# High and low code columns in one stationary tile, a term-ordered first FFN unit, and scores ahead of the span product in block 2

### What is the reference?

```python
x = x + 0.5 * swiglu(rmsnorm(x, ffn1_norm), wg, wu, wd)        # FF = 2816
x = x + mixing(rmsnorm(x, mix_norm)) @ w_out
x = x + 0.5 * swiglu(rmsnorm(x, ffn2_norm), wg, wu, wd)
# block 1 mixing: neighbourhood attention + gated linear attention, whose gates come from
#   gf_code, gb_code = h @ w_in[:, 3072:3104]     (16 + 16 columns, the "codes")
#   log_gf = log_sigmoid(gf_code @ w_gate_f + b_gate_f) / 16, the same backwards
# block 2 mixing: forgetting attention (ff = h @ 4 columns, a forget bias, a cumulative sum),
#   dilated attention with a partial rotation of q and k, and an HGRN2 recurrence
```

### What was edited?

Four parts. (1) The code weights lie in one tile `code_st`: high columns and low columns side by side (64 columns a chunk in block 1, 100 in block 2 with the low ones from column 64). Two products a chunk replace three. Block 1 adds the two parts by doubled rows of the gate weights; block 2 adds them on DVE. POOL clears the tile at the start. (2) In the first two units PE takes high by high first, then low activations, then low weights, half by half; the warm-up loop behind the first turn is 6 instead of 12; ACT and DVE take the third and fourth quarter of the activations between the halves of unit 1. (3) In block 2's slots the scores, and the rotation, stand ahead of the span step. (4) The host arrays follow.

```diff
@@ sbuf
-        code_hi = sb("code_hi", [P, KC * CODES], F32R)
-        code_lo = sb("code_lo", [P, KC * CODES], F32R)
+        code_st = sb("code_st", [P, KC * CODES_ST], F32R)
...
@@ gpsimd
             pool.memset(fbias[:, :], 0.0).then_inc(const_set, 1)
+            pool.memset(code_st[:, :].bitcast(F32), 0.0).then_inc(code_cleared, 1)
@@ enter
-                    spin(ident, (1, 12)[i])
+                    spin(ident, (1, 6)[i])
+            def first_terms(banks, u, term, kk, k):
+                for t in range(2):
+                    tok = slice(t * P, (t + 1) * P)
+                    a, w = ((h_hi, w_hi), (h_lo, w_hi), (h_hi, w_lo))[term]
+                    last = mm(banks[t][:, :], a[:, k, tok], w[u][:, kk * 512:kk * 512 + 512], start=(k == 0 and term == 0), stop=(k == KC - 1 and term == 2))
...
+            def first_front(banks, nn, v):
+                for half in range(2):
+                    two = (2 * half, 2 * half + 1)
+                    pe.wait_ge(hhi_ready, 4 * nn + half + 1)
+                    for kk in two:
+                        pe.wait_ge((first_hi, half_hi, hi_done, hi_done)[kk], 1)
+                        first_terms(banks, 0, 0, kk, kk)
+                    if half == 0:
+                        for i in range(2, 4):
+                            wait_x(pe, v, i)
+                            turn(nn, x, 1, i - 2)
+                    pe.wait_ge(hlo_ready, 4 * nn + half + 1)
+                    for kk in two:
+                        first_terms(banks, 0, 1, kk, kk)
+                    for kk in two:
+                        pe.wait_ge((first_lo, half_lo, lo_done, lo_done)[kk], 1)
+                        last = first_terms(banks, 0, 2, kk, kk)
+                return last
...
@@ entry_unit
-                    code = products(PD[0][0:rows, 0:T], [(code_hi[:, w], h_hi[:, k, :]), (code_hi[:, w], h_lo[:, k, :]), (code_lo[:, w], h_hi[:, k, :])],
-                                    k == 0, k == KC - 1)
+                    code = products(PD[0][0:rows, 0:T], [(code_st[:, w], h_hi[:, k, :]), (code_st[:, w], h_lo[:, k, :])], k == 0, k == KC - 1)
@@ slot
-                if i in SPAN_AFTER[b]:
+                if b == 0 and i in SPAN_AFTER[b]:
                     span_step(b, L, SPAN_AFTER[b][i])
                 if item is not None:
                     scores(b, L, item)
                 if b == 1 and i == ROTATE_AFTER:
                     pe.wait_ge(max_ready, 8 * layer_no(b, L) + 3)
                     pe.wait_ge(evicted, plain_no(b, L, i))
                     for n in range(2):
                         mm(PX[n][:, :], rot_m[:, :], (aq, ak)[n][:, 2:4, :], start=True, stop=True).then_inc(rot_ready, 1)
+                if b == 1 and i in SPAN_AFTER[b]:
+                    span_step(b, L, SPAN_AFTER[b][i])
                 if turned is not None:
                     heads(b, L, turned)
@@ scalar, ffn (and the same on vector)
                     for half in range(2):
+                        turned_hi(b, L, 2 * j, [half + 2])
                         half_high(1, half)
-                    turned_hi(b, L, 2 * j, [2, 3])
@@ vector, forget_sums
-                tt(z, PD[0][0:36, 0:T], rs[0:36, :], ALU.mult)
+                v.tensor_copy(z, PD[0][0:36, 0:T])
+                dve.drain()
+                tt(z, z, PD[0][64:100, 0:T], ALU.add)
+                dve.drain()
+                tt(z, z, rs[0:36, :], ALU.mult)
```

More of the change, by code:

```diff
@@ L108, in build @@
         act_lo = [sb(f"act_lo{i}", [P, 2, T], F32R) for i in range(2)]
[L109 to L110 removed]
+        code_st = sb("code_st", [P, KC * CODES_ST], F32R)
+        code_two = [code_st[:, 0:KC * 64].rearrange("p (k d two c) -> p k d two c", k=KC, d=2, two=2),
+                    code_st[:, :].rearrange("p (k m) -> p k m", k=KC)]
         rms = sb("rms", [P, 2])
@@ L158, in build @@
         pT = part(9216, 2, 512)
-        codes, cw = part(9216, T), part(9216 + T, KC, CODES)
+        codes, cw = part(9216, T), part(9216 + T, KC, 32)
         qk1, qks1 = part(10240, 2, 2, T), part(11264, 2, 2, T)
@@ L504, in enter, with first_back @@
                     turn(None, x, 0, i)
-                    spin(ident, (1, 12)[i])
+                    spin(ident, (1, 6)[i])
[4 more added lines that the diff above has]
+                    last = mm(banks[t][:, :], a[:, k, tok], w[u][:, kk * 512:kk * 512 + 512], start=(k == 0 and term == 0), stop=(k == KC - 1 and term == 2))
+                    if (k, term, t) == (KC - 1, 2, 0):
+                        last.then_inc(tile_ready, 1)
+                return last
[16 more added lines that the diff above has]
+                        last = first_terms(banks, 0, 2, kk, kk)
+                return last
+            def first_back(banks, nn):
+                for half in range(2):
+                    two = (2 * half, 2 * half + 1)
+                    pe.wait_ge(hhi_ready, 4 * nn + half + 3)
+                    pe.wait_ge((half_hi, hi_done)[half], 2)
+                    for kk in two:
+                        first_terms(banks, 1, 0, kk, kk + 4)
+                    pe.wait_ge(hlo_ready, 4 * nn + half + 3)
+                    for kk in two:
+                        first_terms(banks, 1, 1, kk, kk + 4)
+                    pe.wait_ge((half_lo, lo_done)[half], 2)
+                    for kk in two:
+                        last = first_terms(banks, 1, 2, kk, kk + 4)
+                return last
             def ffn(b, L, j):
@@ L516, in front @@
                         pe.wait_ge(a_ready, 2 * ffn_no(b, L, j, g))
+                    if u == 0:
+                        first_front(banks, nn, v).then_inc(used, 1)
+                        return
                     for kk in range(4):
-                        if u == 0 and kk < 3:
-                            pe.wait_ge((first_lo, half_lo, lo_done)[kk], 1)
                         if g == 0 and kk % 2 == 0:
@@ L523, in front @@
                             last = gate_up(banks, u, t, kk, kk)
[L524 to L527, removed]
                         if g == 0 and kk == 0 and u > 0:
@@ L534, in back @@
                     u = ffn_use(b, L, j, "back", g)
-                    if u > 1:
-                        ready(u)
+                    if u == 1:
+                        first_back(banks, nn).then_inc(used, 1)
+                        return
+                    ready(u)
                     for t in range(2):
                         for kk in range(4):
-                            if u == 1 and t == 0 and kk % 2 == 0:
-                                pe.wait_ge((half_lo, lo_done)[kk // 2], 2)
                             if g == 0 and t == 0 and kk % 2 == 0:
@@ L697, in entry_unit @@
                 nn, v, u = norm_no(b, L, 1), x_no(b, L, 1), mix_use(b, L, 0)
-                rows = (48, 36)[b]
+                rows, width = ((64, 64), (100, CODES_ST))[b]
                 hi, lo = ready(u)
@@ L753, in code_gates @@
                 for c in (0, 2, 1, 3):
-                    rows = slice(32 * (c // 2), 32 * (c // 2) + 16)
+                    rows = slice(32 * (c // 2), 32 * (c // 2) + 32)
                     last = mm(PD[3 * (c // 2)][:, (c % 2) * T:(c % 2 + 1) * T], gw[rows, c * P:(c + 1) * P], codes[rows, :],
@@ L1329, in ffn @@
                     for half in range(2):
+                        turned_lo(b, L, 2 * j, [half + 2])
                         half_low(1, half)
-                    turned_lo(b, L, 2 * j, [2, 3])
                     split(use_of("front", 1))
@@ L1611, in mixing @@
                     dve.wait_ge(code_ready, lno + 1)
-                    tt(codes[0:48, :], PD[0][0:48, 0:T], rs[0:48, :], ALU.mult).then_inc(code_copied, 1)
+                    tt(codes[0:64, :], PD[0][0:64, 0:T], rs[0:64, :], ALU.mult).then_inc(code_copied, 1)
                     split(mix_use(b, L, 2))
@@ L1859 @@
 SIN_SET = 9
-CODES = 48
+CODES_ST = 100
 CODES_AT = 8
```

35 lines of the change are left out of this document (21 added, 14 removed).

### What did one profiled run look like?

One profiled execution on the slowest core, in us unless ns is written; L12 is line 12 of the kernel. 1 busy time (PEld: TensorE's weight loads), 2 busy tenths in 40 slices (PEclk: granted clock), 3 DMA queues, 4 the chain that ended last, 5 costly groups with the idle time before them and its releaser, 6 DMA issues.

```text
span 2001.1 us, 26859 instructions
## 1 busy us (share of the span) xinstructions
PE 1988.7 (99%) x10938; PEld 1670.2 (83%) x10938; DVE 1374.1 (69%) x1690; ACT 1066.5 (53%) x1358; POOL 33.9 (2%) x45
## 2 busy tenths in 40 slices
PE   9999999999999999999999999999999999999998
PEld 8888888888888888888888898888888889888887
DVE  6666976666666696766666669766666666976665
ACT  5555676445544567544554466754455446665444
POOL 0120002000000000000000000000000000000000
PEclk9999999999999999999999999999999999999999
DMA  7765426666566443666566644356656664436662
GB/s 296 257 231 185 169 107 208 229 227 211 193 238 224 176 148 106 227 229 228 187 224 228 225 154 168 113 197 224 228 196 219 231 228 159 168 109 209 221 223 82
DMA packets 144971, 394.27 MB, mean 197 GB/s; under 512 B 81360, under 2 KB 100112, under 8 KB 102480
## 3 DMA queue, kind: packets, MB, share of 16 engines
q1 hardware_dynamic: 142832, 387.49, 55.7%
q0 software_dynamic: 1584, 4.71, 0.9%
q10 hardware_dynamic: 432, 0.35, 0.1%
HBM read 372.86 MB, written 19.66 MB: 196 GB/s over the span
## 4 chain that ended last, share of the span: by engine, by line
PE 90%; DVE 6%; ACT 2%; DVEq 1%; issue 1%; ACTq 0%
PE bank L425 84%; DVE w_lo L1240 2%; PE bank L470 1%; PE bank L607 1%; PE bank L691 1%; DVE arena L1374 1%; PE bank L675 1%; PE bank L653 1%; ACT w_hi L838 0%; DVE arena L1461 0%; PE bank L494 0%; PE bank L621 0%; PE bank L550 0%; DVEq L1462 0%; DVE arena L1538 0%
## 5 line engine op out<-in xcount | busy, mean ns | idle before, releaser
L1240 DVE TENSOR_TENSOR w_lo<-raw,w_hi 128x2048 fp32r<-128x2048 f32 x330 | 756.4, 2293 | 374.5 <-ACT w_hi L838 374.0
L838 ACT ACTIVATE w_hi<-raw 128x2048 fp32r<-128x2048 f32 x330 | 629.3, 1909 | 244.3 <-PE bank L425 241.8
L425 PE MATMUL bank<-w_hi,h_hi 128*128 128x512 f32 x1536 | 602.1, 392 | 1.0 <-DVE arena L1538 0.8
L425 PE MATMUL bank<-w_hi,h_lo 128*128 128x512 f32 x1536 | 598.1, 389 | 0.0
L425 PE MATMUL bank<-w_lo,h_hi 128*128 128x512 f32 x1536 | 597.9, 389 | 0.0
L425 PEld LDWEIGHTS bank<-w_hi,h_hi 128*128 128x128 f32 x1536 | 288.3, 188 | 64.4 <-issue 2.2
L425 PEld LDWEIGHTS bank<-w_hi,h_lo 128*128 128x128 f32 x1536 | 288.3, 188 | 60.5
L425 PEld LDWEIGHTS bank<-w_lo,h_hi 128*128 128x128 f32 x1536 | 288.4, 188 | 58.4
L425 PE MATMUL bank<-w_hi,act_hi 128*128 128x512 f32 x832 | 327.5, 394 | 0.8 <-ACT h L1073 0.8
L425 PE MATMUL bank<-w_hi,act_lo 128*128 128x512 f32 x832 | 324.2, 390 | 0.0
L425 PE MATMUL bank<-w_lo,act_hi 128*128 128x512 f32 x832 | 324.0, 389 | 0.0
(11 more groups left out here) (220 smaller groups left out, 1396.0 us busy)
## 6 DMA issues: line engine op xcount, KB each, us to landing
raw<-stream SPq DMA_DIRECT2D x331, 1024.0 KB, 4.9
spill<-scratch SPq DMA_DIRECT2D x71, 256.0 KB, 3.6
scratch<-spill SPq DMA_DIRECT2D x71, 256.0 KB, 2.7
arena<-rpb POOLq DMA_DIRECT2D x4, 438.0 KB, 6.4
x<-xt SPq DMA_DIRECT2D x4, 256.0 KB, 5.4
raw<-stream SPq DMA_DIRECT2D x2, 512.0 KB, 5.8
arena<-final_gain POOLq DMA_DIRECT2D x2, 512.0 KB, 4.3
out<-x SPq DMA_DIRECT2D x3, 256.0 KB, 2.5
```

The costliest lines, as they stand in the source:

```text
L425: last = mm(o, a, r, start=start and n == 0, stop=stop and n == len(pairs) - 1)
L838: fn(w_hi[u % SLOTS][:, :], raw[u % RAW][:, :], ACT.Copy).then_inc(hi_done, 1)
L1240: tt(w_lo[u % SLOTS][:, :], raw[u % RAW][:, :], w_hi[u % SLOTS][:, :].bitcast(F32), ALU.subtract).then_inc(lo_done, 1)
```

### How fast was the old version?

| | |
|---|---|
| time, median of 3 runs | 2003.17 us (2003.03 to 2003.52) |
| profiled execution, first to last instruction | 2001.1 us |
| PE, DVE, ACT, POOL busy | 99%, 69%, 53%, 2% |
| granted TensorE clock, mean | 0.999 (1 is 2.4 GHz) |
| DMA | 394 MB, mean 197 GB/s |

### What happened to the run time?

The kernel needs nearly the same time, 0.19% more.

The changed kernel takes **2007.12 us** (median of 15 runs) against 2003.03 us for the kernel before on the same chip (15 runs): a ratio of 1.0019, with an interval of 1.0012 to 1.0027. Two of the changed kernel's 15 runs took 2821 and 11352 us; the ratio is taken without them. The kernel is 4.1 us slower, and the interval lies clear of 1; 2007.3 was forecast, and the 4.1 stands right at the 4.0 us that the prediction took as its border between slower and the same. The profiled execution went from 2001.1 to 2005.6 us.

The account below looks back on a forecast made before the run. PE's queue was taken as the bound (99% busy), but in block 2's slots the order between PE and DVE. Terms -1.9 - 1.0 + 7.0 = +4.1 us on 2003.17 gave 2007.3 us; range with rivals B and C 2003.6 to 2008.8.

Parts of the forecast that it names:

- block 1's entries: Block 1's two mixer entries: eight code products fewer save 0.93 us each, -1.9 us for two layers (-1.7 to -1.9).
- first units: Start of the first FFN: first product at 9.2 in place of 10.30, -1.0 us (-0.6 to -1.1).
- block 2, a layer: Block 2's mixers: +3.5 us a layer, the entry's 0.93 included; +7.0 for two (+5.2 to +8.0).
- slot 9 and what hangs on it: Block 2, slot 9: span behind the rotation makes DVE's rotation 2.65 us late (2.4 to 3.1), passed whole to PE.
- slots 12 and 13: Block 2: scores ahead of the span add 0.63 in slot 12, 0.42 in slot 13; a wait takes 0.2 back.
- entry, head and slot 6: Block 2: PE's 0.93 saving lost, all but 0.1 us, as slot 6's scores wait for DVE's forget tables.
- Slot 11's two waits: Block 2, slot 11, sign of being right: PE's idle ahead of L675 and L691 grown to over 2 us in sum.
- The feared fall of the clock: Start, behind the shorter warm-up: granted clock below 2.4 GHz while PE stands still 0.8 us, making the first units longer.
- B: Rival, block 2: the delay dies on the way, PE pays only 1.85 us a layer; 2004.0 us, chance 0.14.
- A: Rival, block 2's slots: fewer tiling-mode drains decide, 0.17 us back a slot with heads; 1996.5 us, chance 0.08.
- C: Rival, start: POOL's clearing of the code tile holds up the start, +0.85 us; 2008.2 us, chance 0.12.

Follow-up runs that it names:

- run 2: Changed kernel with slot 9 of block 2 alone back in the old order (span step ahead of the rotation): 2001.43 us.
- run 4: Changed kernel with only slots 12 and 13 of block 2 back in the old order (span steps first): 2005.39 us.
- run 6: Kernel before with the code part alone (one stationary tile, two products in place of three, DVE's two added operations): 2000.53 us.
- run 5: Changed kernel with slot 6 alone of block 2 back to the span step ahead of the scores: 2006.18 us.
- run 8: Changed kernel with the new order kept in slots 7 and 8 of block 2 only, the old order in its other slots: 1999.03 us.
- run 1: Changed kernel with all of block 2's slots back in the old order (span step ahead of scores and rotation), other parts kept: 1999.2 us.
- run 9: Changed kernel with all block 2 slots in the old order, plus two further DVE operations in block 2's head: 2000.93 us.
- run 11: Kernel before with the new order of the first two units alone and the old warm-up spin of 12: 2002.29 us.
- run 10: Kernel before with the second warm-up spin of 6 in place of 12 and nothing else: 2003.04 us.
- run 3: Kernel before with nothing but the new order in block 2's slots: 2010.48 us.
- run 7: Kernel before with the new order of the first two units and the shorter spin, code products and slots as before: 2001.76 us.

### Why the prediction came out

**The sum.** Forecast -1.9 - 1.0 + 7.0 = +4.1; measured +4.1 by time, and by the stages -1.86 - 0.92 + 7.32 = +4.54 for the span.

| term | predicted | measured |
|---|---|---|
| block 1's entries | -1.9 | -0.88 - 0.98 |
| first units | -1.0 (-0.6 to -1.1) | -0.92 in the trace after; -1.3 alone, by time |
| block 2, a layer | +3.5 | +3.89, +3.43 |
| of it slot 9 and what hangs on it | 2.65 (2.4 to 3.1) | 2.84, 2.82 (run 2) |
| of it slots 12 and 13 | 0.63 + 0.42 - 0.2 | 0.84, 0.75 (run 4) |
| of it entry, head and slot 6 | -0.1 | -0.21, -0.27 (run 6) + 0.43, 0.33 (run 5) |

The forecast's three parts make 3.4 and not 3.5, because its 2.65 is counted on the clock of before and holds the 0.1 of the last row already. Measured, the parts make 2.84 + 0.84 + 0.22 = 3.90 in layer 1, against 3.89, and 3.63 in layer 2, against 3.43. They leave out slots 7 and 8, where the new order made +0.03 and -0.29 (run 8 against run 1, with the old order in all other slots); with these it is 3.93 and 3.34.

**Entries.** 16 code products are left in each, and each of the removed eight was worth its distance to the next start. Stationary tiles of 64 and 100 columns cost nothing against 48 and 36. The timeline of after at the third entry:

```profile
1172.92 0.28 PE L427 MATMUL bank<-h_hi,code_st 128*100 128x256 f32 x1
1173.04 0.28 PE L427 MATMUL bank<-h_lo,code_st 128*100 128x256 f32 x1
1173.16 0.28 PE L427 MATMUL bank<-h_hi,w_hi 128*128 128x256 f32 x1
```

**Head and slot 6: right in place, too narrow in cause.** In the trace of after the place is as worked out: the tables end at 1220.57 on the clock of before (1217.38 + 0.41, plus 2.78 by which the entry starts earlier; forecast 1220.5), and PE leaves slot 6 0.05 us early in layer 1 and 0.11 late in layer 2 (forecast 0.1 early). But the prediction laid the whole loss of the entry's 0.93 on slot 6, on the scores' wait for the tables. Run 6 shows that most of it is lost with the old order too, where slots 6 and 9 wait for nothing new: DVE's two added operations eat 0.72 and 0.66. Slot 7's transposes pay for them, through ACT's normalising (0.44 and 0.59), and in layer 1 slot 11 (0.29), places that the prediction didn't name here. Run 9 shows much the same price, 0.70, for two more operations. The order in slot 6 costs 0.43 and 0.33 on top (run 5), about half of what the prediction gave it. Put together from runs 5 and 6 the net is +0.2 and +0.1 in place of -0.1.

**Slot 9.** Mechanism, order of events and place as forecast: PE idle ahead of L821, DVE idle for over 3 us ahead of the span's copy. The eviction ended 0.2 us later than worked out (1242.80 + 0.68, plus 2.78 by which the entry starts earlier, makes 1246.26 in place of 1246.05). The order in slot 6 makes it late: with that slot put back, and the same head, the eviction ends 71.17 us behind the entry's start, in place of 71.57 (run 5; 71.14 before). DVE's rotation is 2.85 late on the clock of before (1247.59 + 2.78 against 1247.52); put back, the slot is worth 2.84. Forecast were 2.65, with bounds that hold both. Slot 11's two waits, 0.78 and 1.43, make 2.2 in sum, as the prediction asked for.

**Slots 12 and 13.** The two terms are right: against run 4, ACT's copy of the span in slot 12 starts 0.62 later behind the entry's start, and its normalising in slot 13 0.63 (forecast 0.63), and the scores take 0.42. The parts behind them are not: the recurrence's wait of 0.19 wasn't counted, and 0.15 and 0.28 come back where 0.2 was forecast. The sum, 0.84 and 0.75 in place of 0.85, holds because these two nearly cancel.

**First units: the size came out, the reason only in part.** The first product started at 9.00, and not at 9.2 behind the weights; the warm-up ran up to 8.93, and no 0.8 us of standing still came. The second turn of x and what follows it, in the traces of before, of run 11 and of after:

```profile
7.26 0.60 PE L470 MATMUL bank<-square,x 128*128 128x128 f32 x4
...
7.11 0.60 PE L470 MATMUL bank<-square,x 128*128 128x128 f32 x4
10.15 1.19 PE L512 MATMUL bank<-w_hi,h_hi 128*128 128x512 f32 x4
...
7.00 0.60 PE L472 MATMUL bank<-square,x 128*128 128x128 f32 x4
7.43 1.50 PE L496 MATMUL bank<-square 128*128 128x128 f32 x12
9.00 1.17 PE L514 MATMUL bank<-w_hi,h_hi 128*128 128x512 f32 x4
```

The first product comes 3.04 us behind that turn before (7.26 to 10.30) and 3.04 in run 11, where it no longer waits for the low weights but the loop is the old one; after, with the shorter loop, 2.00. So it was the warm-up loop that set it, and not the weights: the low ones were ready at just that time before (10.16 by the earlier trace rows). The prediction had it the other way round, with the shorter loop as "no cost". Its end of the loop at 8.4 counts six records for the six products that are left; they are 12, since 12 products make the 24 of the earlier trace rows, and their 1.50 from 7.70 on give 9.2, with no time left to stand still.

The feared fall of the clock has no row; the stretches of the start in the kernel after (PE, PEld, DVE, ACT, POOL busy, granted clock, DMA share, GB/s) show full clock:

```profile
8.00:12.00 4.00, 3.93 (x26) 3.15 (x25) 3.54 (x7) 3.83 (x8) 0.00 (x0) 1.00 1.06 413
12.00:24.00 12.00, 12.00 (x55) 9.91 (x54) 8.01 (x12) 10.60 (x19) 0.00 (x0) 1.00 1.01 399
```

The working took the start of the first product as what is gained. Run 10 shows that the shorter loop gives this only in the new order: in the old one PE waits for the low weights and for the low activations instead, and the time is the same.

**The rivals.** B (the delay dies on the way, 2004.0) fell with run 2. A (the drains decide, 1996.5) fell with run 3, though its price, 0.17, is about right: 0.15 us for a slot whose array changes its mode once less (run 8; slot 8 2.64 in place of 2.79). The Trainium skill ("TensorEngine Tiling (Array Packing)", "Key Properties") says that a change of tiling mode drains the engine; the traces agree in that a slot with one change less is 0.15 shorter, though no run here tells the drain apart from other effects of the order. Columns alone don't make such a gap: in block 1's entries after, products of 64 and of 128 columns alternate with starts 0.118 us apart, as far as those of 128 columns among themselves. What decided the time, who waits for the work that was moved to the back, is another matter. C (POOL's clearing holds up the start, 2008.2) fell in the trace of after:

```profile
0.80 0.78 POOL L368 MEMSET code_st<- 128x800 f32 x1
0.83 0.17 DVE L1867 MEMSET near<- 128x128 f32 x1 [0.83 <-PEq L2058]
...
1.05 2.50 PE L496 MATMUL bank<-near 128*128 128x128 f32 x10 [1.05 <-DVE near L1867]
```

DVE's clearing starts inside POOL's and takes 0.17 as before; PE starts at 1.05, as it did. The Trainium skill ("SBUF — State Buffer", "SBUF: two separate sides") has DVE ask for the port pair that it shares with GpSimd only in a 2-port perf mode or with two inputs from SBUF. DVE's clearing has no input; the trace agrees with the page in that it took 0.17 beside POOL's, as it does alone.

**How much of it was luck.** The range of 5.2 us rested on few unknowns and the terms held to 0.4 each. That the total is within 0.2 by time owes something to errors that cancel: block 2 cost 0.3 more than forecast, and the start gave 0.4 more by time (run 7) than in the trace of after: -1.3 - 1.86 + 7.32 = +4.2. The first units' term was met although the loop, and not the weights, set the first product.

### What carries over to other kernels?

In an in-order queue, look first at what the moved instruction stood in front of: a step that waits for nothing (here the span) belongs in the gap ahead of one that waits (tables, rotation), and putting the waiting one first costs its wait and then the whole chain that the other engine had built on the step behind it. A saving on the busiest engine is kept only where the next stage starts from its result; where another engine sets the pace, that engine's added operations can cost most of their length, here with DVE busy for only 69% of the span. Measure the parts of a combined change one by one: the codes and the first units were worth -3.8 us here, and the slots' order, +7.9, hid them.

### What was unexpected on the hardware?

A start is not one number: over 13 traces the first transpose of x began between 5.25 and 6.34 us. That isn't the landing of x, as the expectation of run 10 has it: in none of them is PE idle ahead of that transpose. The warm-up in front of it ran at another pace, in the traces of before and of run 9:

```profile
1.06 5.49 PE L494 MATMUL bank<-near 128*128 128x128 f32 x24 [1.06 <-DVE near L1809]
...
1.05 4.35 PE L496 MATMUL bank<-near 128*128 128x128 f32 x24 [1.05 <-DVE near L1868]
```

The records start 0.21 us apart at first and 0.11 later; run 9 gets to the faster pace within this loop, the execution of before not. The ratio is that of the two clock levels, 1.2 and 2.4 GHz, but the view of the granted clock reads 1.00 throughout, so that the clock is the cause is not shown. What a change of the start was worth at the first mixer ranged from -0.92 to -1.63 in the eight traces with the new order and the shorter loop, and not in the order of these starts (-0.92 with 6.33, -0.99 with 5.25, -1.63 with 5.39).

A clearing on DVE (0.83 to 1.00) and one on POOL (0.80 to 1.58) ran side by side, and DVE's took 0.17 us as it did alone.
